# Down projection of a decoder block: a new order on VectorE, half tiles of the residual, another layout of the gate rows, and token sums on GpSimd

**Trace summary.** How to read it: one execution, slowest core, us unless ns; L and a number is a source line. 1 busy time by engine, 2 the same in 40 slices (tenths; PEclk the granted TensorE clock), 3 DMA queues, 4 the chain that set the end, 5 groups by cost and what they waited for, 6 DMA issues and landing times.

```text
span 3798.7 us, 54895 instructions; the slowest of 8 cores (3747.0 to 3798.7 us)
## 1 busy us (share of the span) xinstructions
PE 3549.4 (93%) x17632; PEld 1656.4 (44%) x17632; DVE 2073.8 (55%) x3945; ACT 1170.7 (31%) x2073; POOL 159.5 (4%) x302
## 2 busy tenths in 40 slices
PE   6989887999987999999699999999999998998998
PEld 3445444444433444444244444444444443443443
DVE  3356665455451211112133677777777787667667
ACT  5345554123331111111022444444444442002002
POOL 0000000000000000000000000000000000000000
PEclk9999998999998999999888999999999998999999
DMA  8368676232255334222754366667533346536543
GB/s 234 85 110 134 121 134 110 47 62 41 41 92 96 57 63 75 46 46 42 178 186 150 72 108 106 103 103 114 95 67 67 64 97 195 166 117 202 195 136 119
DMA packets 372369, 406.32 MB, mean 107 GB/s; under 512 B 254592, under 2 KB 308480, under 8 KB 359040
## 3 DMA queue, kind: packets, MB, share of 16 engines
q0 software_dynamic: 41632, 185.62, 26.7%
q1 hardware_dynamic: 330464, 217.19, 22.2%
HBM read 414.80 MB, written 100.14 MB: 136 GB/s over the span
## 4 chain that ended last, share of the span: by engine, by line
PE 82%; DMA 7%; DVE 5%; issue 4%; SPq 1%; ACT 1%; DVEq 0%; ACTq 0%
PE ps L780 27%; PE ps L379 27%; PE ps L892 12%; PE ps L387 7%; PE ps L731 6%; DMA m_pt<-m_p 2%; DVE m_s L1399 1%; DMA o_mgt<-scr_mg 1%; DMA d_a<-scr_gt 1%; PE ps L510 1%; PE ps L543 1%; DMA p_xt<-x 1%; DVE d_t L1745 1%; DVE e_x L1781 1%; DMA scr_mfill<-m_k 1%
## 5 line engine op out<-in xcount | busy, mean ns | idle before, releaser
L379 PE MATMUL ps<-hT,wt 128*128 128x512 bf16 x3712 | 847.2, 383 | 5.3 <-DVE r_rt L1296 3.1
L379 PEld LDWEIGHTS ps<-hT,wt 128*128 128x128 bf16 x3712 | 362.0, 99 | 426.4 <-issue 20.7
L1554 DVE TENSOR_TENSOR g_sg<-ps,g_sg 128x512 f32<-128x512 f32 x128 | 82.5, 686 | 508.8 <-PE ps L379 507.5
L387 PE MATMUL ps<-wv,hT 128*128 128x512 bf16 x1536 | 359.3, 386 | 0.0
L1781 DVE TENSOR_TENSOR e_x<-ps,e_x 128x512 f32<-128x512 f32 x336 | 230.8, 689 | 181.5 <-PE ps L892 171.4
L780 PE MATMUL ps<-h,fring 128*128 128x512 f16 x1376 | 325.0, 379 | 1.5 <-ACT f_ua L1185 1.5
L780 PE MATMUL ps<-h,f_t 128*128 128x512 f16 x1376 | 325.0, 379 | 0.5 <-ACT f_u L1160 0.5
L780 PE MATMUL ps<-h_s,f_t 128*128 128x512 f16 x1376 | 311.0, 379 | 0.4 <-DVE h L1594 0.4
L731 PE MATMUL ps<-o_wout,o_mgt 128*128 128x512 bf16 x1024 | 255.4, 417 | 33.9 <-DMA o_mgt<-scr_mg 33.9
L892 PE MATMUL ps<-d_b,d_a 128*128 128x512 f16 x1056 | 244.4, 386 | 35.4 <-DMA d_a<-scr_gt 15.0
L1081 ACT ACTIVATE g_sg<-ps 128x512 f32<-128x512 f32 x128 | 69.5, 594 | 540.7 <-DVE g_mg L1559 540.6
(11 more groups left out here) (164 smaller groups left out, 4199.6 us busy)
## 6 DMA issues: line engine op xcount, KB each, us to landing
fring<-w_upt POOLq DMA_DIRECT2D x98, 512.0 KB, 9.1
wt<-w_cols POOLq DMA_DIRECT2D x71, 512.0 KB, 7.9
d_b<-scr_w POOLq DMA_DIRECT2D x32, 896.0 KB, 5.2
scr_gt<-f_g SPq DMA_DIRECT2D x88, 256.0 KB, 2.6
p_xt<-x SPq DMA_DIRECT2D x16, 1024.0 KB, 12.1
o_xb<-x SPq DMA_DIRECT2D x16, 1024.0 KB, 6.7
scr_x<-o_xb SPq DMA_DIRECT2D x16, 1024.0 KB, 4.8
d_b<-scr_w POOLq DMA_DIRECT2D x16, 1024.0 KB, 12.2
```

The source lines that it names most:

```text
L379: mm = pe.matmul(k.ps[bank][:, :], wt[:, w0 + kc, :], acts[:, kc, j * 512:(j + 1) * 512], start=(kc == 0), stop=(kc == last))
L387: mm = pe.matmul(k.ps[bank][:, :], k.tile["hT"][:, kc, t * 128:(t + 1) * 128], k.tile["wv"][:, kc, :], start=(kc == 0), stop=(kc == KC - 1))
L1554: a = dve.tensor_tensor(out=sg[i][:], in0=k.ps[base + i][:, :], in1=sg[i][:], op=ALU.mult)
```

**Old kernel.**

- time, three runs: 3771.57, 3773.36, 3808.41 us
- the profiled execution: 3799.74 us
- its span on the slowest core (core 7): 3798.7 us
- spans of all cores: 3747.0 to 3798.7 us
- TensorE busy over the span: 93%
- VectorE, ScalarE, GpSimd busy: 55%, 31%, 4%
- down projection: from about 3188 us to the end
- one visit of seven-tile blocks, steady, by the chain of waits: 43.84 us
- TensorE waiting on VectorE in the down projection: 13.2 us for d_t (13 times), 12.8 us for e_x (4 times, 9.3 us the longest), 7.6 us for d_b (11 times)
- a weight block of 896 KB, issue to landing, median: 5.2 us

**Computes.**

```python
def reference(x, ..., w_ffn_up, conv_w, conv_b, w_ffn_down, final_norm_w):   # x: 8 x 2048 x 2048
    ...                                # retention + block-sparse attention, merged, added to x
    h2 = rmsnorm(x, ffn_norm_w[l])
    up = causal_dwconv(h2 @ w_ffn_up[l], conv_w[l], conv_b[l])
    a, b = jnp.split(up, 2, axis=-1)
    x = x + (jax.nn.silu(a) * b) @ w_ffn_down[l]      # 2048 x 5632 @ 5632 x 2048 per core
    return rmsnorm(x, final_norm_w)
```

**Change tried.**

- Gate rows lie in DRAM as [8, 128, 44*256] instead of [44, 128, 2048]: one load of a unit's rows reads one unbroken run of 7 or 8 KB in each partition where it read 14 or 16 runs of 512 bytes; a store now writes four runs of 512 bytes where it wrote one of 2 KB.
- The four token sums of each set of gate rows go from VectorE to GpSimd, in the same queue as the loads of the weight blocks.
- Residual tiles are loaded, finished and stored in two halves of 1,024 columns, and the second halves of the first eight tiles are finished some units later.
- VectorE has a fixed list of adds and fillers for each unit, with another list in the unit before a change of weight block. ScalarE takes the root of the mean square of the first of two tiles before it squares the second.

```diff
     th, kp, cp = D_VISITS[w]
     pe.wait_ge(*k.dve_out.at("d_s1", m))
     pe.wait_ge(*k.dve_out.at("d_t2", w))
-    pe.wait_ge(*k.dve_out.at("d_sum2", th, kp, u))
+    pe.wait_ge(*k.pool_out.at("d_sum2", th, kp, u))
...
         act.activation(out=T["e_junk"][:], in_=T[f"e_x{i}"][:, 1024 * cp:1024 * cp + 1024], func=AF.Square,
                        accum_out=T[f"e_s{cp}"][:, t:t + 1]).then_inc(*k.act_out.mark("e_sq", cp, t))
-    if cp == 0:
-        return
-    for row in range(2):
-        t = 8 * th + 2 * u + row
+        if cp == 0:
+            continue
         act.wait_ge(*k.act_out.at("e_sq", 1, t))
         act.activation(out=T["e_ss"][:, t:t + 1], in_=T["e_s1"][:, t:t + 1], func=AF.Identity,
...
-    for which in (1, 2, 3, 4):
-        dve_d_sum(dve, k, 0, 0, which)
+    dve_d_add(dve, k, 0, "s1")
     dve_f_block(dve, k, NU - 1, "f_c12")
     dve_f_edge(dve, k, NU - 1)
+    dve_d_add(dve, k, 0, "c11")
...
-    if kp == 0 and cp == 0:
-        dve.wait_ge(*k.xr_in[2 * u + row].at(th))
+    if kp == 0:
+        dve.wait_ge(*k.xr_in[2 * u + row][cp].at(th))
...
-def dve_d_final(dve, k, m, row):
+def dve_d_final(dve, k, t, half):
+
+    T = k.tile
+    x, cs = T[f"e_x{t % 8}"], slice(1024 * half, 1024 * half + 1024)
+    if half == 0:
+        if t == 0:
+            dve.wait_ge(*k.const_in.at("final"))
+        dve.wait_ge(*k.act_out.at("e_sd", t))
+        dve.reciprocal(T["e_rstd"][:, t:t + 1], T["e_sd"][:, t:t + 1]).then_inc(*k.dve_out.mark("e_rstd", t))
+        dve.wait_ge(*k.dve_out.at("e_rstd", t))
+    dve.scalar_tensor_tensor(out=x[:, cs], in0=x[:, cs], scalar=T["e_rstd"][:, t:t + 1], in1=T["e_wbc"][:, cs],
+                             op0=ALU.mult, op1=ALU.mult).then_inc(*k.dve_out.mark("e_y", t, half))
+
+
+ADDS = (("u2", 0), ("c22", 0), ("s1", 1), ("u3", 0), ("c11", 1), ("c12", 0), ("c21", 0))
+ADDS_TURN = (("u2", 0), ("T", 1, 0), ("T", 1, 1), ("c22", 0), ("T", 2, 0), ("u3", 0), ("T", 2, 1), ("s1", 1), ("c11", 1),
+             ("c12", 0), ("T", 3, 0), ("c21", 0))
+FIRST_HALVES = {m + 1: 8 * D_VISITS[w][0] + 2 * u for m, (w, u) in enumerate(D_UNITS) if D_VISITS[w][1:] == (2, 1)}
+SECOND_HALVES = {25: (0, 1, 4), 26: (2, 3, 5), 28: (6, 7), 45: (8, 9), 46: (10, 11), 47: (12, 13)}
+
+
+def dve_d_fillers(m):
+
     w, u = D_UNITS[m]
-    t = 8 * D_VISITS[w][0] + 2 * u + row
-    if t == 0:
-        dve.wait_ge(*k.const_in.at("final"))
-    xr = k.tile[f"e_x{2 * u + row}"]
-    dve_rstd(dve, k, "e", t, xr, k.tile["e_wbc"], xr).then_inc(*k.dve_out.mark("e_y", t))
-
-
-def dve_d_between(dve, k, m, place):
-
-    w, u = D_UNITS[m]
-    th, kp, cp = D_VISITS[w]
-    s = 3 * th + kp
-    if u == 3 and w + 1 < NDV and 1 <= place <= 4:
-        dve_d_weights(dve, k, w + 1, *((1, 0), (1, 1), (2, 0), (2, 1))[place - 1])
-    if u == 0 and place in (0, 1, 3, 4):
-        dve_d_weights(dve, k, w, *{0: (3, 0), 1: (3, 1), 3: (4, 0), 4: (4, 1)}[place])
-    if m == 0 and place in (2, 3):
-        dve_f_tap(dve, k, NU - 1, "a", 3 - place)
-    elif m == 1 and place in (0, 1):
-        dve_f_tap(dve, k, NU - 1, "b", 1 - place)
-    elif m == 1 and place == 2:
+    todo = {}
+    if u == 0:
+        todo.update({1: [("T", 3, 1)], 3: [("T", 4, 0)], 5: [("T", 4, 1)]} if w else
+                    {0: [("T", 3, 0)], 1: [("T", 3, 1)], 3: [("T", 4, 0)], 5: [("T", 4, 1)]})
+    if m == 0:
+        todo.setdefault(2, []).append(("tap", "a", 1))
+        todo.setdefault(4, []).insert(0, ("tap", "a", 0))
+    if m == 1:
+        for place, what in enumerate((("tap", "b", 1), ("tap", "b", 0), ("gate",))):
+            todo.setdefault(place, []).append(what)
+    if m in FIRST_HALVES:
+        for row, place in ((0, 1), (1, 3)):
+            todo.setdefault(place, []).append(("F", FIRST_HALVES[m] + row, 0))
+    for i, t in enumerate(SECOND_HALVES.get(m, ())):
+        todo.setdefault(4 + i, []).append(("F", t, 1))
+    return todo
+
+
+def dve_d_do(dve, k, m, w, what):
+    if what[0] == "T":
+        dve_d_weights(dve, k, w, what[1], what[2])
+    elif what[0] == "F":
+        dve_d_final(dve, k, what[1], what[2])
+    elif what[0] == "tap":
+        dve_f_tap(dve, k, NU - 1, what[1], what[2])
+    elif what[0] == "gate":
         dve_f_gate(dve, k, NU - 1)
         k.dve_out.also("end", "ffn_up")
-    turn = {(0, 1): (s, 2), (0, 2): (s, 3), (1, 1): (s + 1, 0), (1, 2): (s + 1, 1)}.get((cp, u))
-    if m == 0:
-        turn = (0, 1)
-    if turn is not None and turn[0] < 6 and place >= 3:
-        dve_d_sum(dve, k, *turn, place - 2)
-    if m >= 1 and place in (3, 5):
-        w0, u0 = D_UNITS[m - 1]
-        if D_VISITS[w0][1:] == (2, 1):
-            dve_d_final(dve, k, m - 1, (place - 3) // 2)
+    elif m + what[1] < ND:
+        dve_d_add(dve, k, m + what[1], what[0])
 
 
 def dve_ffn_down(dve, k):
-    dve_d_add(dve, k, 0, "s1")
-    dve_d_add(dve, k, 0, "c11")
-    for m in range(ND):
-        for place, (ahead, what) in enumerate(((0, "u2"), (0, "c22"), (1, "s1"), (0, "u3"), (1, "c11"), (0, "c12"),
-                                               (0, "c21"))):
-            if m + ahead < ND:
-                dve_d_add(dve, k, m + ahead, what)
-            dve_d_between(dve, k, m, place)
+    for m, (w, u) in enumerate(D_UNITS):
+        turning = u == 3 and w + 1 < NDV
+        todo = dve_d_fillers(m)
+        place = 0
+        for what in ADDS_TURN if turning else ADDS:
+            dve_d_do(dve, k, m, w + 1, what)
+            if what[0] == "T":
+                continue
+            for more in todo.get(place, ()):
+                dve_d_do(dve, k, m, w, more)
+            place += 1
     for row in range(2):
-        dve_d_final(dve, k, ND - 1, row)
+        for half in range(2):
+            dve_d_final(dve, k, 14 + row, half)
...
+def pool_d_sum(pool, k, s, u, which):
+
+    T = k.tile
+    th, kp = divmod(s, 3)
+    H = KPS[kp][1]
+    a = T[f"d_a{u}"]
+    a11, a12, a21, a22 = (a[:, 0:H, 0:128], a[:, H:2 * H, 0:128], a[:, 0:H, 128:256], a[:, H:2 * H, 128:256])
+    s1, s2, s4 = (T[f"d_s{n}{u}"][:, 0:H, :] for n in (1, 2, 4))
+    if which == 1:
+        pool.wait_ge(*k.gtt_in[u].at(th, kp))
+    else:
+        pool.wait_ge(*k.pool_out.at("d_sum2" if which == 4 else "d_sum1", th, kp, u))
+    out, x, y, op = {1: (s1, a21, a22, ALU.add), 2: (s2, s1, a11, ALU.subtract), 3: (a21, a11, a21, ALU.subtract),
+                     4: (s4, a12, s2, ALU.subtract)}[which]
+    pool.tensor_tensor(out=out, in0=x, in1=y, op=op).then_inc(*k.pool_out.mark(f"d_sum{which}", th, kp, u))
...
-        pool.wait_ge(*(k.psum_full.at("end", "ffn_up") if w == 1 else k.psum_full.at("d_p4", d_last_of(w - 2))))
+        pool.wait_ge(*k.psum_full.at("d_p4", 0 if w == 1 else d_last_of(w - 2)))
...
-    for w in range(1, NDV):
-        for name in ("b12", "b22", "b11", "b21"):
-            pool_dw(pool, k, w, name)
+    for which in (1, 2, 3, 4):
+        pool_d_sum(pool, k, 0, 0, which)
+    for m, (w, u) in enumerate(D_UNITS):
+        th, kp, cp = D_VISITS[w]
+        s = 3 * th + kp
+        turn = (0, 1) if m == 0 else {(0, 1): (s, 2), (0, 2): (s, 3), (1, 1): (s + 1, 0), (1, 2): (s + 1, 1)}.get((cp, u))
+        if turn is not None and turn[0] < 6:
+            for which in (1, 2, 3, 4):
+                pool_d_sum(pool, k, *turn, which)
+        if u == 0 and w + 1 < NDV:
+            pool_dw(pool, k, w + 1, "b12")
+            pool_dw(pool, k, w + 1, "b22")
+        elif u == 2 and w + 1 < NDV:
+            pool_dw(pool, k, w + 1, "b11")
+            pool_dw(pool, k, w + 1, "b21")
...
-        sp.dma_start(out=k.gt[c][:, p * 1024:(p + 1) * 1024], in_=T[f"f_g{n % 2}"][:]).then_inc(
-            *k.gt_out[n % 2].mark(n))
+        sp.dma_start(out=k.gt[4 * p:4 * p + 4, :, c * 256:(c + 1) * 256].rearrange("u p n -> p u n"),
+                     in_=T[f"f_g{n % 2}"][:].rearrange("p (u n) -> p u n", n=256)).then_inc(*k.gt_out[n % 2].mark(n))
         k.gt_out[n % 2].also("all")
...
 
     th, kp = divmod(s, 3)
     c0, H = KPS[kp]
-    first = 1024 * th + 256 * u
-    sp.dma_start(out=k.tile[f"d_a{u}"][:, 0:2 * H, :],
-                 in_=k.gt[c0:c0 + 2 * H, :, first:first + 256].rearrange("c p n -> p c n")).then_inc(
-        *k.gtt_in[u].mark(th, kp))
-
-
-def sp_load_xr(sp, k, t):
+    sp.dma_start(out=k.tile[f"d_a{u}"][:, 0:2 * H, :].rearrange("p c n -> p (c n)"),
+                 in_=k.gt[4 * th + u][:, c0 * 256:(c0 + 2 * H) * 256]).then_inc(*k.gtt_in[u].mark(th, kp))
+
+
+def sp_load_xr(sp, k, t, half):
     if t >= 8:
-        sp.wait_ge(*k.xr_out[t % 8].at(t - 8))
-    sp.dma_start(out=k.tile[f"e_x{t % 8}"][:], in_=k.x2[t * 128:(t + 1) * 128, :]).then_inc(*k.xr_in[t % 8].mark(t // 8))
-
-
-def sp_store_out(sp, k, t):
-    sp.wait_ge(*k.dve_out.at("e_y", t))
-    sp.dma_start(out=k.dram["out"][t * 128:(t + 1) * 128, :], in_=k.tile[f"e_x{t % 8}"][:]).then_inc(
-        *k.xr_out[t % 8].mark(t))
+        sp.wait_ge(*k.xr_out[t % 8][half].at(t - 8))
+    cs = slice(1024 * half, 1024 * half + 1024)
```

(78 more changed lines are left out.)

**Predicted.** TensorE was taken to bound the kernel in the down projection. From 3773 us, gains of 35 and costs of 47 gave 3785; the forecast said 3784 us, range 3740 to 3825.

**Effect.** Run time went up by 1.7%.

The change makes the kernel slower: against the kernel before, the ratio of the times is 1.0174, with a 95% interval of 1.0132 to 1.0216. The profiled execution of the changed kernel took 3833.9 us, with spans of 3809.6 to 3832.9 us on the eight cores. (On this chip the cores of a die can fall into a state of lower clock for a whole execution; all times compared here are from executions without it.)

The account below looks back on a forecast made before the run.

Parts of the forecast that it names:

- the price of the contention: Down projection: GpSimd's token sums running beside VectorE's weight differences may slow both, +3 us.
- The gain: Down projection: shorter gate-row loads and residual halves save 14 us at the entry, 17 at the middle, 4 at the tail.
- the order of c12 and t4: Weight-block changes: a difference formed after an add that awaits a product delays the next product, about 2.5 us, +13 over 11.
- The queue: Down projection: GpSimd issues a weight-block load only behind four sums, 5 us late in each of five changes, +25 us.
- The 6 us at the entry: Entry of the down projection: the weight-block load issued behind GpSimd's sums costs +6 us.
- 2 us for a sum: GpSimd's token sums: guessed at twice VectorE's unpacked rate (0.69 us for 512 columns), 2 us each.
- forecast -14: Entry of the down projection: shorter gate-row transfers and spread residual loads save 14 us.
- The loss of 24 us there: Entry of the down projection, before the change: TensorE loses roughly 24 us, counting the stretches beside the 112-matmul one.
- forecast -17: Change of token half in the down projection: shorter gate-row transfers and spread residual loads save 17 us.
- forecast -4: Tail of the down projection: half tiles finished and stored earlier save 4 us.

**Why the prediction was wrong.**

The forecast was 3784 us, with a range up to 3825; the profiled execution took 3834, and the measured loss is 1.7%, where the sum had given 0.3%. Its direction held. The step that failed is the price of the contention, sums on GpSimd beside VectorE's weight differences: +3 us in the sum, 36 us in the runs. The gain was mis-sized too (35 us in the sum, 18.3 shown), and so was the order of c12 and t4 (13 us in the sum, 23.5 shown). Added up from the medians of the profiles, the runs give -18.3 us for the rest of the change, +23.5 for the order of c12 and t4 and +61.3 for the sums on GpSimd, together the 66.5 us lost; the forecast had -35, +13 and +34, together +12.

**The main cause of the measured outcome is that GpSimd forms the token sums.** With the sums back on VectorE and all else of the change kept, the down projection takes 607.3 us instead of 660.6 and the up projection 1074.1 instead of 1082.1, that is 61.3 of the 66.5 us lost. This loss has two parts, by two mechanisms:

- *The queue, forecast about right at five changes.* The prediction said that GpSimd would issue the load of block b11 only behind four sums, 5 us late in five changes of block (25 us), and 6 us more at the entry. With the two block loads moved ahead of the sums in those five visits, and the sums still on GpSimd, the down projection fell by 29.7 us (660.6 to 630.9). The 6 us at the entry do not show as an effect of the queue: with fills that keep GpSimd busy nearly as long, the first 400 matmuls of the down projection took 104.3 us, and with the sums back on VectorE 105.4. That 2 us for a sum fits was partly luck: the stated working, twice 0.69 us for 512 columns, gives 2.4 us for 896, and the trace has means of 1.9 to 2.1 us. The Trainium skill, GPSIMD Engine Reference, "Elementwise — side-by-side cycle accounting", has 4497 ns for an addition over 2,048 float32 columns, which is an estimate of 1.97 us for 896; these float16 sums agree, at 1.88 us undisturbed. The chain of core 0 of the changed kernel shows one such place; the load stands right behind the sum:

```profile
3375.99 13.40 PE ps L893 x62
3389.38 1.81 POOL d_s L1910
3391.20 6.74 DMA d_b<-scr_w
3397.93 0.24 issue
3398.18 12.90 PE ps L893 x49
```

- *The contention, the step that failed.* The prediction gave 3 us to sums that run beside VectorE's weight differences. With GpSimd filling the same tiles instead of summing into them, at the same places of its queue, 28.4 us went from the down projection, 10.4 of them within its first 400 matmuls (114.7 to 104.3 us), and 7.7 us from the up projection: 36 us. A sum and a VectorE operation that takes both inputs from SBUF do not run side by side; one stands still until the other is through. It is plainest at the end of the up projection, where nothing waits for the sums. On core 4 of the changed kernel, VectorE's row and then GpSimd's:

```profile
3122.50 3.55 DVE L1627 SCALAR_TENSOR_TENSOR f_ya<-f_ua,f_convw,f_ya 128x1024 f32<-128x1024 f32 x1 [0.26 <-DVE f_ub L1644]
3125.97 2.61 DVE L1611 TENSOR_TENSOR f_t<-fring,fring 128x1024 f16<-128x1024 f16 x1
3128.51 3.14 DVE L1627 SCALAR_TENSOR_TENSOR f_ya<-f_ua,f_convw,f_ya 128x1024 f32<-128x1024 f32 x1
```

```profile
3122.80 2.16 POOL L1910 TENSOR_TENSOR d_s<-d_a 128x1024 f16<-128x1024 f16 x1
3125.10 2.93 POOL L1910 TENSOR_TENSOR d_s<-d_s,d_a 128x1024 f16<-128x1024 f16 x1
3128.00 2.56 POOL L1910 TENSOR_TENSOR d_a<-d_a 128x1024 f16<-128x1024 f16 x1
3130.53 3.10 POOL L1910 TENSOR_TENSOR d_s<-d_a,d_s 128x1024 f16<-128x1024 f16 x1
```

The f_t difference takes 0.68 us alone (its median, and its length at this place with fills). Here it starts at 3125.97, lasts 2.61 us, and ends 0.55 us after the sum that began at 3125.10 (it ends at 3128.03). Its wait is counted as busy time, so no list of waits shows it; only the mean length of a group does (0.95 against 1.56 us). The adds with one input from PSUM keep their 0.69 us beside the sums. The Trainium skill, SBUF — State Buffer, "Who interferes with whom", says that a VectorE instruction with two SBUF inputs contends with a GpSimd instruction that reads SBUF, and not with one that only writes it; the trace and the run with fills agree in both halves. Four sums in a row hold VectorE up four times, and at a change of block VectorE's differences are what TensorE waits for. In the up projection one more wait of TensorE appeared, 5.8 us for an operation of VectorE that came late; with fills it is gone.

The two parts come to 29.7 + 36.1 = 65.8 us, against 61.3 with the sums back on VectorE. They were measured one after the other and not each alone, and VectorE's own sums, 0.62 us each, are not there in the run with fills; how the 4.5 us divide is open.

**Part of the loss is TensorE's clock, for which the forecast had no term.** The waits are followed by matmuls at a granted clock of 0.50. In the down projection TensorE was busy at 0.50 for 16 us before and for 55 us in the changed kernel (clock records and matmuls of the trace, median of eight cores). Half of that time is lost, so 8 us before and 27 after: 19 of the 58.5 us. The lost time was 16 us with the block loads ahead of the sums and 8 us with fills, so the clock is about 12 of the 29.7 us and 7 of the 28.4.

**The order of c12 and t4 was forecast at +13 us.** The prediction read from the list of adds that the product p4 would wait for the difference t4, and t4 for c12, an add that must wait for p3, the product just before p4. With that one piece moved ahead of c12, the down projection of the changed kernel became 11.0 us shorter. Without GpSimd's sums the same edit was worth 23.5 us (607.3 to 583.8). In both pairs the wait for t differences fell by 15 to 17 us on core 4; with the sums on GpSimd part of that came back as wait for blocks (32.5 to 41.6 us on core 0).

**The gain was forecast at 35 us and is smaller.** With the sums on VectorE and t4 in its better place the down projection is 18.3 us under the kernel before (583.8 against 602.1). The loads of gate rows did become shorter, but TensorE did not gain as much. By the matmuls of the trace, median of eight cores, the first 400 of the down projection took 101.7 us before and 98.3 in that kernel (-3.4, forecast -14); matmuls 1,120 to 1,400, which hold the change of token half, 82.4 and 73.5 (-8.9, forecast -17); the last 196 and the tail 61.2 and 58.2 (-3.0, forecast -4). The layout alone, put into the kernel before, gave 1.9 us. At the entry two things are short of the forecast. The loss of 24 us there was read from core 7, whose first 400 matmuls took 111.5 us; the other seven cores took 100.1 to 104.4, against 86.7 at full pace, so they had only 13 to 18 us to lose. And the next transfer became the last to land: on the chain of core 4, with the sums on VectorE, a weight block of 1,024 KB for the second visit takes 12.5 us. The same load took 8.9 us in the kernel before and 8.6 with the new layout alone. In the middle it is the half tiles of the residual themselves:

```profile
3207.67 6.31 DMA d_a<-scr_gt
3214.33 1.90 PE ps L893 x8
3216.76 12.51 DMA d_b<-scr_w
...
3474.80 12.48 DMA e_x<-scr_x
```

That the half tiles, which the change now loads at the entry, slow that block is argued from the order of the transfers; no run took them away.

**What to carry to other kernels.**

Before work goes from VectorE to GpSimd, look at what each operation reads: here VectorE's operations with both inputs in SBUF and GpSimd's sums, which read SBUF, held each other up, and the adds with an input in PSUM did not suffer. The loss hides in busy time, so compare mean lengths of the same group before and after. Look also at what else stands in that engine's queue: four sums of 2 us ahead of the load of a block cost about 6 us at each of five changes (29.7 us), some of it as lower clock after the wait. And shortening the transfer that lands last pays only down to the next transfer in the same stretch.

**What the hardware showed that had not been expected.**

A wait of TensorE cost more than its own length here. On core 0 of the changed kernel TensorE stood for about 5 us, until 3295.05 us, for a weight block, and then ran at half speed for another 5 us. The stretches around it (PE, PEld, DVE, ACT, POOL, granted clock, DMA share, GB/s):

```profile
3276.00:3289.00 13.00, 13.00 (x62) 5.93 (x61) 5.24 (x8) 0.00 (x0) 8.48 (x6) 1.00 0.21 69
3290.00:3295.00 5.00, 0.15 (x1) 0.00 (x0) 0.03 (x1) 0.00 (x0) 0.00 (x0) 0.83 0.98 401
3295.00:3297.00 2.00, 1.95 (x5) 0.72 (x6) 2.00 (x3) 0.00 (x0) 0.00 (x0) 0.50 0.57 240
3297.00:3299.00 2.00, 2.00 (x6) 0.73 (x5) 1.79 (x3) 0.00 (x0) 0.00 (x0) 0.50 0.00 0
...
3301.00:3303.00 2.00, 2.00 (x11) 0.92 (x10) 1.79 (x3) 0.00 (x0) 0.00 (x0) 1.00 0.00 0
```

The clock stands at 0.50 (1.2 GHz) with 5 or 6 matmuls in 2 us, and then at 1.00 (2.4 GHz) with 11. This wait of about 5 us so cost some 2.5 us more than its own length (12 matmuls 0.43 instead of 0.217 us apart). On core 4 it adds up for the whole stage. With the block loads ahead of the sums, the listed waits of TensorE in the down projection fell by 21.8 us (89.1 to 67.3), but the stage by 34.7 us (667.1 to 632.4). TensorE's busy time at 0.50 fell from 61.4 to 32.0 us, and half of that is 14.7 us: waits and clock together give 36.5 us, within 2 us of the stage.
